# Modulation products on PE, a 32-token form for experts, and extra matmuls in PE's waits

### What does this kernel compute?

```python
def ada_modulation(c, w, b):
    m = jax.nn.silu(c) @ w + b
    shift, scale, gate = jnp.split(m, 3, axis=-1)
    return shift, scale, gate
# m=0: even mixer (8 dilated + 8 latent heads)    m=1: dense SwiGLU, hidden 2816
# m=2: odd mixer (4 differential + 8 stick heads) m=3: MoE, 8 experts, top 2, hidden 3584
# each: h = modulate(rmsnorm(x), shift, scale); y = sublayer(h); x = x + gate * rmsnorm(y)

def moe(h, router_w, router_b, w_gate, w_up, w_down):
    ...
    out = jnp.zeros_like(t)
    for e in range(N_EXPERTS):
        out = out + gates[:, e:e + 1].astype(t.dtype) * swiglu(t, w_gate[e], w_up[e], w_down[e])
    return out.reshape(b, s_len, d)
```

### What does the change do?

- A class "quad" (up to 32 tokens, four k-slices in four column groups of PE) is put before "pair".
- The modulations of m=1 and m=3 go to PE in twelve units of 1 MB each (`late_rows`), loaded by POOL into two (m=1) or three (m=3) free buffers, each refilled when PE has used it. PE takes them up between the operations of the even heads (m=1), and of the differential heads and the first two stick-breaking pairs (m=3). DVE copies three rows of results for each. ACT's multiplications are gone, and POOL computes only m=2, from the time that m=1 is used.
- `keep_clock` issues matmuls whose result nothing reads, in waits of PE: before the first projection, before and after the transposes of the later sub-layers, in the router and before the experts' gather.
- The values of the differential heads alternate no longer between two banks of PSUM.

```diff
--- before.py
+++ after.py
@@ -57,8 +56,8 @@
 MOE_RING = 7
 SIDES = 5
 WIDTH = {"full": P, "pair": P // 2, "quad": P // 4}
-CLASSES = (("pair",), ("full",), ("full", "quad"), ("full", "pair"), ("full", "full"))
-CLASS_MOST = (64, 128, 160, 192)
+CLASSES = (("quad",), ("pair",), ("full",), ("full", "quad"), ("full", "pair"), ("full", "full"))
+CLASS_MOST = (32, 64, 128, 160, 192)
 SIDE_STEPS = {1: 0, 3: 1, 5: 2, 7: 3, 9: 4}
 UNIT_KINDS = [("a", 0), ("b", 0)] + [u for s in range(MOE_NB - 1) for u in (("a", s + 1), ("b", s + 1), ("d", s))] + [("d", MOE_NB - 1)]
 UNIT_OF = {u: i for i, u in enumerate(UNIT_KINDS)}
@@ -162,8 +162,10 @@
     lat_sq, lat_v = (y_sb[:, c, :].rearrange("p (i t) -> p i t", i=4) for c in range(2))
     lat_t, lat_r = (xn[:, c, :].rearrange("p (i t) -> p i t", i=4) for c in range(2))
     ada_row = [ada_fg[:, a:a + 512] for a in (0, 512, 2 * D)]
-    ada_sel = ada_fg[:, 2 * D + 512:2 * D + 768].rearrange("p (h m) -> p h m", h=2)
-    c_rep = ada_fg[:, 2 * D + 768:3 * D].rearrange("p (k m) -> p k m", k=KT)
+    late_row = {1: [ada_bg[:, 2 * D:2 * D + 512], ada_bg[:, 2 * D + 512:3 * D], ada_w[:, 0, 0:512]],
+                3: [ada_bg[:, 2 * D:2 * D + 512], ada_bg[:, 2 * D + 512:3 * D], ada_w[:, 0, 0:512]]}
+    ada_w_flat = ada_w[:].rearrange("p i n -> p (i n)")
+    late_slot = {1: [ada_w_flat, ada_bg[:, 0:2 * D]], 3: [ada_w_flat, ada_bg[:, 0:2 * D], ada_fg[:, 0:2 * D]]}
     rope_t = ada_fg[:, 0:8 * S].rearrange("p (h t) -> p h t", h=8)
     bias = sb("bias", [P, 8, TRI], scope=at)
     bias_w = sb("bias_w", [33, 8], scope=at)
@@ -203,6 +205,7 @@
     MOD_BANK, GATE_BANK, XT_BANK = (3, 5, 1, 5), (6, 6, 2, 6), (4, 0, 4, 0)
     ROW_BANK = (3, 0, 0)
+    LATE_BANK = {1: (6, 7, 6), 3: (6, 6, 6)}
     bias_row = nc.dram_tensor("bias_row", (2, 8, TRI), F32, kind="Internal").ap()
     bias_dram = nc.dram_tensor("bias_dram", (2, 8, P, TRI), F32, kind="Internal").ap()
@@ -550,15 +555,26 @@
         pool.wait_ge(c_ready, 1)
         ada_w_k = A["ada_w"].rearrange("m (k p) n -> m p k n", p=P)
-        def sub_layer(m, i, by_act):
+        def late_units(m):
+
+            slots = late_slot[m]
+            for u in range(12):
+                if u >= len(slots):
+                    pool.wait_ge(late_used[m], u - len(slots) + 1)
+                for i in range(2):
+                    k = 2 * (u % 4) + i
+                    src = ada_w_k[m, :, k, (u // 4) * D:(u // 4 + 1) * D]
+                    nc.gpsimd.dma_start(slots[u % len(slots)][:, i * D:(i + 1) * D], src).then_inc(late_in[m][u % len(slots)], 16)
+
+        def sub_layer(m):
             for n in range(PIECES + 1):
                 if n < PIECES:
                     g, k = n // KT, n % KT
-                    src = ada_w_k[m, :, k:k + 1, g * D:(g + 1) * D].rearrange("m p k n -> (m p) (k n)")
+                    src = ada_w_k[m, :, k, g * D:(g + 1) * D]
                     if n >= 2:
-                        pool.wait_ge(ada_bg_step, 2 * PIECES * i + 2 * (n - 1))
+                        pool.wait_ge(ada_bg_step, 2 * (n - 1))
                     nc.gpsimd.dma_start(ada_w2[n % 2], src).then_inc(ada_bg_in[n % 2], 16)
                 if n >= 1:
                     p = n - 1
@@ -566,32 +582,24 @@
                     acc = ada_bg[:, g * D:(g + 1) * D]
                     w = ada_w2[p % 2]
                     ck = c_silu[:, k:k + 1].to_broadcast([P, D])
-                    done = 2 * PIECES * i + 2 * p
-                    if p < by_act:
-                        pool.wait_ge(ada_multiplied, p + 1)
-                        if k == 0:
-
-                            pool.sem_inc(ada_bg_step, 2)
-                        else:
-                            nc.gpsimd.tensor_tensor(acc, acc, w, ALU.add).then_inc(ada_bg_step, 2)
+                    pool.wait_ge(ada_bg_in[p % 2], 16 * (p // 2 + 1))
+                    if k == 0:
+                        nc.gpsimd.tensor_tensor(acc, w, ck, ALU.mult).then_inc(ada_bg_step, 2)
                     else:
-                        pool.wait_ge(ada_bg_in[p % 2], 8 * PIECES * i + 16 * (p // 2 + 1))
-                        if k == 0:
-                            nc.gpsimd.tensor_tensor(acc, w, ck, ALU.mult).then_inc(ada_bg_step, 2)
-                        else:
-                            nc.gpsimd.tensor_tensor(w, w, ck, ALU.mult).then_inc(ada_bg_step, 1)
-                            pool.wait_ge(ada_bg_step, done + 1)
-                            nc.gpsimd.tensor_tensor(acc, acc, w, ALU.add).then_inc(ada_bg_step, 1)
-                    pool.wait_ge(ada_bg_step, done + 2)
+                        nc.gpsimd.tensor_tensor(w, w, ck, ALU.mult).then_inc(ada_bg_step, 1)
+                        pool.wait_ge(ada_bg_step, 2 * p + 1)
+                        nc.gpsimd.tensor_tensor(acc, acc, w, ALU.add).then_inc(ada_bg_step, 1)
+                    pool.wait_ge(ada_bg_step, 2 * p + 2)
             pool.sem_inc(ada_bg_ready, 1)
+        pool.wait_ge(even_unit_used, 6)
+        late_units(1)
         pool.wait_ge(mod_used, 1)
-        sub_layer(slice(1, 2), 0, ACT_PIECES)
-        with pool.Fori(0, 2) as i:
-
-            pool.wait_ge(mod_used, i + 2)
-            sub_layer(bass.ds(i + 2, 1), i + 1, 0)
+        sub_layer(2)
+
+        pool.wait_ge(mod_used, 2)
+        late_units(3)
     @block.tensor
@@ -617,34 +625,58 @@
                 pe.wait_ge(ada_unit_used, u + 1)
                 pe.sem_inc(ada_row_ps, 1)
+        def late_rows(m, u):
+
+            g, kp = u // 4, u % 4
+            n = len(late_slot[m])
+            bank, before = LATE_BANK[m][g], {1: 3, 3: 6}[m]
+            pe.wait_ge(late_in[m][u % n], 32 * (u // n + 1))
+            if kp == 0 and bank in LATE_BANK[m][:g]:
+                pe.wait_ge(ada_row_sb, before + g - (1 if m == 1 else 0))
+            for i in range(2):
+                for half in range(2):
+                    row = 64 * i + 32 * half
+                    last = mm(ps[row:row + 32, bank, :], c_rep[:, 2 * kp + i, :],
+                              late_slot[m][u % n][:, i * D + half * 512:i * D + (half + 1) * 512], start=(kp == 0), stop=(kp == 3))
+            last.then_inc(late_used[m], 1)
+            if kp == 3:
+                pe.wait_ge(late_used[m], u + 1)
+                pe.sem_inc(ada_row_ps, 1)
+
         def shift_scale(m):
-            if m == 0:
-                pe.wait_ge(ada_row_sb, 2)
+            if m == 2:
+                pe.wait_ge(ada_bg_ready, 1)
                 for j in range(16):
-                    row = ada_row[j // KT][:, (j % 4) * P:(j % 4 + 1) * P]
-                    last = mm(ps[:, MOD_BANK[0], j:j + 1], row, ada_sel[:, (j % KT) // 4, 0:1], start=True, stop=True)
+                    last = mm(ps[:, MOD_BANK[m], j:j + 1], ada_bg[:, j * P:(j + 1) * P], k_ones[:, 0:1], start=True, stop=True)
                 last.then_inc(mod_ps, 1)
+                return
+            rows = ada_row if m == 0 else late_row[m]
+            pe.wait_ge(ada_row_sb, {0: 2, 1: 5, 3: 8}[m])
+            for j in range(16):
+                last = mm(ps[:, MOD_BANK[m], j:j + 1], rows[j // KT][:, (j % 4) * P:(j % 4 + 1) * P],
+                          ada_sel[:, (j % KT) // 4, 0:1], start=True, stop=True)
+            last.then_inc(mod_ps, 1)
+
+        def gate(m):
+
+            if m == 2:
+                for n in range(2):
+                    last = mm(ps[:, GATE_BANK[m] + n, :], k_ones[:], ada_bg[:, 2 * D + n * 512:2 * D + (n + 1) * 512], start=True, stop=True)
+            else:
+                row = ada_row[2] if m == 0 else late_row[m][2]
+                pe.wait_ge(ada_row_sb, {0: 3, 1: 6, 3: 9}[m])
+                for n in range(2):
+                    last = mm(ps[:, GATE_BANK[m] + n, :], ada_sel[:, n, :], row, start=True, stop=True)
+            last.then_inc(gate_ps, 1)
+            if m in (1, 2):
+                pe.wait_ge(gate_ps, m + 1)
                 pe.sem_inc(mod_used, 1)
-                return
-            pe.wait_ge(ada_bg_ready, m)
-            for j in range(16):
-                last = mm(ps[:, MOD_BANK[m], j:j + 1], ada_bg[:, j * P:(j + 1) * P], k_ones[:, 0:1], start=True, stop=True)
-            last.then_inc(mod_ps, 1)
-
-        def gate(m):
-
-            if m == 0:
-                pe.wait_ge(ada_row_sb, 3)
-                for n in range(2):
-                    last = mm(ps[:, GATE_BANK[0] + n, :], ada_sel[:, n, :], ada_row[2], start=True, stop=True)
-                last.then_inc(gate_ps, 1)
-                return
-            for n in range(2):
-                last = mm(ps[:, GATE_BANK[m] + n, :], k_ones[:], ada_bg[:, 2 * D + n * 512:2 * D + (n + 1) * 512], start=True, stop=True)
-            last.then_inc(gate_ps, 1)
-            pe.wait_ge(gate_ps, m + 1)
-            pe.sem_inc(mod_used, 1)
+
+        def keep_clock(n, bank, cols=k_causal[:]):
+
+            for _ in range(n):
+                mm(ps[:, bank, 0:cols.shape[-1]], k_ident[:], cols, start=True, stop=True)
         def modulation(m):
             shift_scale(m)
```

(71 more changed lines are left out.)

### What did one profiled run look like?

The page is one execution under the profiler, slowest core; times in us unless marked ns, Lnnn a source line. Parts: engine busy times, 40 slices in busy tenths (PEclk is TensorE's granted clock), DMA queues, the critical chain, the costliest instruction groups (busy, mean ns, idle before and its releaser), DMA issues.

```text
span 1857.1 us, 21703 instructions
## 1 busy us (share of the span) xinstructions
PE 1647.2 (89%) x7654; PEld 1045.2 (56%) x7655; DVE 731.9 (39%) x839; ACT 618.9 (33%) x871; POOL 336.4 (18%) x196
## 2 busy tenths in 40 slices
PE   4987979998993998989979998988999898899896
PEld 2754758886882575433436665434666443688332
DVE  1049456664108313010046564005565300788102
ACT  1323434433003522111135553114555211676211
POOL 0448048890787000000000000000000000000000
PEclk8985979998895588999999999999999999999999
DMA  9973077874673043999997675998776699999896
GB/s 349 356 253 110 1 254 259 261 267 137 209 247 99 0 136 135 373 374 373 373 319 256 229 241 181 364 374 306 234 252 222 203 371 374 343 344 346 283 376 227
DMA packets 349789, 483.25 MB, mean 260 GB/s; under 512 B 16565, under 2 KB 303879, under 8 KB 349703
## 3 DMA queue, kind: packets, MB, share of 16 engines
q1 hardware_dynamic: 330560, 433.51, 67.9%
q0 software_dynamic: 10368, 37.75, 6.2%
q10 hardware_dynamic: 8775, 10.77, 1.7%
HBM read 480.90 MB, written 4.22 MB: 261 GB/s over the span
## 4 chain that ended last, share of the span: by engine, by line
PE 59%; SPq 18%; DVE 7%; issue 5%; DMA 5%; ACT 4%; ACTq 2%; POOL 0%; DVEq 0%; POOLq 0%; PEldq 0%
SPq L524 12%; PE ps L1039 7%; SPq L518 5%; PE ps L686 5%; PE ps L1030 4%; PE ps L1032 4%; PE ps L1031 4%; PE ps L1080 3%; PE ps L677 3%; PE ps L1070 3%; PE ps L850 2%; PE ps L1056 2%; PE ps L1072 2%; PE ps L1071 2%; PE ps L851 2%
## 5 line engine op out<-in xcount | busy, mean ns | idle before, releaser
L1039 PE MATMUL ps<-ring,ada_bg 128*64 128x512 f32 (+1 forms) x1344 | 274.5, 611 | 25.5 <-DMA ring<-in_moe_w_up 15.0
L1837 DVE TENSOR_TENSOR w_lo<-ring,w_hi 128x2048 fp32r<-128x2048 f32 x108 | 247.0, 2291 | 116.0 <-ACT w_hi L1415 116.0
L1415 ACT ACTIVATE w_hi<-ring 128x2048 fp32r<-128x2048 f32 x108 | 206.3, 1913 | 70.2 <-PE ps L1032 70.2
L1852 DVE TENSOR_TENSOR ada_bg<-ps,g_silu 128x128 f32<-128x128 f32 (+1 forms) x98 | 26.7, 272 | 499.2 <-ACT g_silu L1432 499.2
L1039 PEld LDWEIGHTS ps<-ring,ada_bg 128*64 128x64 f32 (+1 forms) x1344 | 72.3, 130 | 169.6 <-issue 130.9
L1080 PE MATMUL ps<-ring,ada_bg 128*64 128x512 f32 (+1 forms) x672 | 140.9, 601 | 22.4 <-DMA ring<-in_moe_w_down 17.7
L1423 ACT ACTIVATE ada_bg<-ps 128x512 f32<-128x512 f32 x98 | 57.9, 590 | 280.0 <-PE ps L1039 280.0
L584 POOL TENSOR_TENSOR ada_bg<-ada_bg,ada_w 128x1024 f32<-128x1024 f32 x50 | 144.4, 2888 | 3.9
L1030 PE MATMUL ps<-w_hi,x_hi 128*128 128x512 f32 x336 | 137.8, 410 | 3.7 <-DVE w_lo L1837 3.6
L1031 PE MATMUL ps<-w_hi,x_lo 128*128 128x512 f32 x336 | 132.5, 394 | 0.0
L1032 PE MATMUL ps<-w_lo,x_hi 128*128 128x512 f32 x336 | 132.4, 394 | 0.0
(11 more groups left out here) (291 smaller groups left out, 2475.7 us busy)
## 6 DMA issues: line engine op xcount, KB each, us to landing
ring<-in_moe_w_gate SPq DMA_DIRECT2D x192, 512.0 KB, 7.7
ring<-in_moe_w_up SPq DMA_DIRECT2D x192, 512.0 KB, 9.3
ring<-in_moe_w_down SPq DMA_DIRECT2D x192, 512.0 KB, 7.4
ada_w<-in_ada_w POOLq DMA_DIRECT2D x72, 512.0 KB, 4.1
ring_extra<-in_moe_w_gate SPq DMA_DIRECT2D x32, 512.0 KB, 4.6
ring_extra<-in_moe_w_up SPq DMA_DIRECT2D x32, 512.0 KB, 6.1
ring_extra<-in_moe_w_down SPq DMA_DIRECT2D x32, 512.0 KB, 7.8
ring<-in_ada_w SPq DMA_DIRECT2D x24, 512.0 KB, 10.2
```

The costliest lines, as they stand in the source:

```text
L1039: last = mm(ps[row:row + w, c, :], x_raw[:, k, 0:w], m_slot(units[t])[:, q], start=(k < tiles), stop=(k >= KT - tiles))
L1415: do(w_hi[t][:], m_slot(i)[:], ACT.Copy).then_inc(m_w_hi, 1)
L1837: v.tensor_tensor(w_lo[t][:], m_slot(i)[:], w_hi[t][:].bitcast(F32), ALU.subtract).then_inc(m_w_lo, 1)
```

### What were the times without the change?

| | before |
|---|---|
| median of 3 runs | 1851.47 us (1849.2 to 1851.72) |
| the profiled execution: time, span | 1858.87 us, 1857.1 us |
| busy in the span: PE, DVE, ACT, POOL | 1647.2, 731.9, 618.9, 336.4 us |
| the 16 even heads | from 139.6 to 202.9 us |
| the 4 differential heads | from 557.6 to 601 us |
| granted PE clock in 120-160, 160-200, 560-600, 600-640 us | 0.71, 0.62, 0.53, 0.59 |
| granted PE clock in 240-280, 440-480, 680-720 us (changes of sub-layer) | 0.73, 0.70, 0.66 |
| granted PE clock, DMA in 760-920 us (MoE, experts of the class "pair") | 1.00, 373 to 376 GB/s |
| POOL busy in 120-160, 160-200, 560-600 us | 28.75, 21.34, 31.78 us of 40 |

### Did it help?

Run time went down by 1.3%.

| | before | after |
|---|---|---|
| median | 1850.34 us (1842.89 to 1851.72, 4 runs) | 1820.29 us (1815.93 to 1826.35, 4 runs) |
| ratio after / before | | 0.9869, 95% interval 0.9841 to 0.9898 |
| the profiled execution: time, span | 1858.87, 1857.1 us | 1821.85, 1820.1 us |
| busy: PE, DVE, ACT, POOL | 1647.2, 731.9, 618.9, 336.4 us | 1613.9, 674.4, 600.2, 178.0 us |

The account below looks back on a forecast made before the run. Even and differential heads were taken as held by DVE, and DVE by POOL; the small experts by DMA at 373 to 376 GB/s. Terms of minus 5, 10, 14, 15 and 4 sum to minus 48: 1804 us, between 1788 and 1824.

Parts of the forecast that it names:

- Even projections, forecast minus 5: Even projections: PE's 4.92 us wait for ACT goes, modulation units give back 2, a full-clock first projection gains 2.5; minus 5.
- Even heads, forecast minus 10: Even heads: POOL gone; ten heads with a unit at 3.8 us, six at 2.2, end 3; 54 instead of 63 us.
- Differential heads, forecast minus 14: Differential heads: DVE's stalls are some 22 of 43 us; nine late loads and PE's 11 us take part back; minus 14.
- Kept clock, forecast minus 15: Changes of sub-layer: unread matmuls keep PE's clock; 3.5 us dense sub-layer, 5 odd, 7 router and gather; minus 15.
- Experts, forecast minus 4: MoE: quad halves PE's work but transfers remain; only start and last block gain, 1 to 2 us an expert; minus 4.
- The forecast's case for a slower kernel: Heads: PE waits for late loads at half clock, 7 us per unit for 22; 30 us later, 1862 us; chance 0.03.

### Why was the prediction right in its direction and wrong in its size?

**The main cause.** The kernel became 24 us faster because it reaches the experts 26.0 us sooner (673.1 against 699.05 us in a second trace of the kernel before), by two things together: the modulation of two sub-layers left POOL and ACT, and PE kept its clock over the changes of sub-layer. With the modulation moved alone the trace was 10.2 us ahead at that point, with the unread matmuls alone 7.4 us. The second had won 4.5 us early in the even projections and lost 7.8 us in them, because PE then waited 8.22 us, in place of 0.44, for a copy of ACT, which still multiplied for the modulation; with the modulation moved, that wait is 0.44 us. Without it the two parts would add up to 25 us, and together they reach 21.2 and 26.0 us, in two kernels alike up to that point. These are single traces, and the kernel before had the wait at 4.92 us in one and 0.44 in the other, so how much of it the unread matmuls brought about is open.

Neither part alone changed the measured time: modulation alone 1842.2 us, unread matmuls alone 1844.1 us, the kernel before 1844.2 us. Together, without the new class, they took 1815.9 us. What each had won was lost again in two experts, the third and the fifth, at whose entries PE stood still 3.3 to 6.1 us longer than in the kernel before; with both and without the class it stood there as long as before (4.32 and 4.38 us).

**The forecast was a gain of 48 us, to 1804 us: half came.** The direction and the time within 1788 to 1824 us held; the sum did not. Against the second trace of the kernel before, its five terms of 5, 10, 14, 15 and 4 us came as 5, 3, 5 and 13 us won and 3 us lost. The even heads fell short by 7 us, the differential heads by 9, the experts by 7:

- *Even projections, forecast minus 5.* Minus 5.2 us at the first even head. The sum held, its reason not: it was read from a wait of 4.92 us for ACT in the first trace, and in the second that wait was 0.44 us. The gain is there before that point: the changed kernel is 4.8 us ahead of the second trace (1.9 of the first) behind its first projections, where PE's granted clock from 45 to 50 us is 0.85 in place of 0.50; forecast for that were 2.5 us.
- *Even heads, forecast minus 10, at 3.8 us for a head with a unit of modulation. This step failed.* From the first score to the gate product they took 60.5 us, against 63.4. That DVE is held by POOL was right: with POOL's operations cut to 8 columns the kernel before needed 46.8 us. PE's added products cost nothing either: with them, and only the later units' loads left out, it was 46.7 us. The loads cost the 13.8 us. The first four heads took 21.5 us in place of the 15.2 forecast, the next six, with a unit each, 3.5 us each, so the steady state was priced well. The first unit to be loaded again was waited for 5.00 us behind the first head, and PE, which takes its instructions in order, held scores and transposes back; then the clock was at half, and the same product took 1.93 us in place of 1.06 until 153 us. I had priced a transfer at full rate and a round trip, and not the start, when both buffers are used up at once in front of the first head: their reloads, 2 MB, and 1 MB of the dense sub-layer's weights go out between 128.8 and 133 us.
- *Differential heads, forecast minus 14. This step failed too.* Minus 4.6 us against the second trace (32.9 us against 37.5), 10.6 against the first (43.4). Six of the missing 9 us are the base: the 43 us were one execution's, while the second trace, and that of the kernel with the unread matmuls alone, had 37.5 and 37.4. The rest is late loads: they cost 4 us of the 32.9, and without them the heads took 28.9 us, what had been forecast. One wait of 4.69 us is for DVE's copy out of the single bank for the rows. Here the added products were not free: with POOL narrow and no units the heads took 20.8 us.
- *Kept clock, forecast minus 15.* The mechanism was right: the 16 transposes of three sub-layers took 1.75 to 1.96 us in place of 3.35 to 3.66, the first odd projections 27.86 us in place of 30.87 (29.55 in the second trace). The stages that it was forecast for are 5.2, 3.3 and 4.8 us shorter, 13 together. Between kernels with and without the unread matmuls the traces differ at the gather by 7.4, 11.0 and 21.3 us, and two kernels alike up to there differ by 5 us, so only the size is shown.
- *Experts, forecast minus 4. This step failed.* Plus 3.1 us in the traces. That DMA holds the small experts was right: 372 to 377 GB/s with either class. The three experts of the new class were 0.8 to 2.2 us shorter than without it. The cost was not in the estimate: the sixth expert, whose own class did not change, waited 3.99 us at its entry and took 120.7 us in place of 115.6 without the class.

The forecast's case for a slower kernel (7 us for each of 22 late units, 30 us in all, 1862 us) did not add up either: 22 times 7 is 154 us, and 19 units are loaded again. They cost 17.8 us in all.

**The entries to the experts** are what the prediction left out altogether, and they are as large as its terms. In kernels whose code for the experts is the same, the third and fifth took 202.0 and 202.3 us, or 207.2 and 208.5 us with 80 more matmul records placed ahead; PE idled 4.41 us at the fifth in one and 10.49 us in the other, its weights in place. That PE waits there for its own instructions no experiment shows, and the profile names no releaser, but the traces speak for it: in each of 21 stops of 2 us or more in an expert's first products, over eight traces, a block of the instruction queue landed, and PE went on 1.4 to 1.9 us later in 16 of them, 3.6 to 3.8 us later in five. At the fifth expert two blocks came 6.2 us apart; with the 4.41 us PE went on behind the first, with the 10.49 us only behind the second. The Trainium skill, "Advanced Engine Details and Errata", section "ISA Cache", says that instructions come in lines of 16 KB, 256 to a line. The trace agrees in size: the changed kernel's 71 transfers carry 1.16 MB, 16 KB each. That the placing of the code decides, and not the moment of arrival, is likely too: with the modulation moved alone PE broke off behind the ninth of 16 records at both entries, with the new class added to that behind the fifth at both. No run moved the code alone, so this stays argued. So does whether the last part of the gain (both parts together 28 us, 21.2 of it ahead of the experts) belongs to the change or to where its code happens to lie.

**POOL and DVE.** Two normalisations took 4.27 us with POOL at its addition of 2.34 us, and 0.55 us without. The Trainium skill, "SBUF — State Buffer", section "Who interferes with whom", says that the two engines share a pair of ports that one instruction holds as a whole, the other waiting; these rows agree.

### What carries over to other kernels?

Work put between the instructions of an engine that runs in order must have its data there beforehand: ask of the first use of every buffer after its refill, not of the mean rate. Before an engine's work in a transfer-bound stage is halved, look at what the stage waits for; here it bought idle time and a lower clock. A part that measures as nothing may have won its microseconds and lost them elsewhere, so compare the traces at a point between, and take a second trace of the same kernel before a difference of one per cent is put down to a cause. Where an engine idles and no releaser is named, see whether the break falls at the same instruction in two visits of the same code.

### What did the runs show of the hardware?

- PE's clock can make added work free: with modulation units between them and their data in place the even heads took 46.7 us at a granted clock of 1.00; without the units, and POOL narrow, 46.8 us at 0.78, a head taking 1.77 us at full clock and 3.88 us at half. In the differential heads it was not free: 28.9 us with units, 20.8 us without.
- At the entry to an expert PE idled up to 10.49 us for nothing that the profile shows, in a kernel that differs from the one with 4.41 us only ahead of the experts; and 3.99 us once while DMA moved 4 GB/s. In two kernels the break fell at the same instruction at both of two entries, and in each of 21 such stops a block of 16 KB of the instruction queue landed, 1.4 to 1.9 us ahead of the end in 16 of them.
- Executions of one kernel on one chip lay between 1833.4 and 1849.3 us (19 of them), and two traces of it differed by 14 us, 6.0 of them in the differential heads, where DVE and POOL meet.
